# Gathering the smaller slot's expert results during the surplus packs, and adding them first

## The edit

The gathers of a tile get other buffers, and their order changes. Five gathers of the smaller slots, restricted to the base slots by a bound on the index, are issued once the base packs' results have landed and the surplus packs' last weights have been loaded. After the surplus packs' stores come five gathers by `latei`, which holds the smaller slot where it is in the surplus and a number out of range elsewhere (such rows are skipped and the buffer keeps what it has), and then five gathers of the larger slots. VectorE waits for the ten gathers of smaller slots, adds all five tiles of them, and then adds the larger slot's rows tile by tile. Three small operations make `latei` behind the routing.

```
--- before.py
+++ after.py
@@ -94,7 +94,7 @@
         def sems(name, n):
             return [sem(f"{name}{i}") for i in range(n)]
 
-        mem = sb("mem", [P, 53 * PG + 8])
+        mem = sb("mem", [P, 53 * PG])
         tab = sb("tab", [P, T_END])
         ps = ctx.enter_context(nc.psum_tensor("ps", [P, 8, 512], F32))
         psf = ps[:, :, :].rearrange("p b n -> p (b n)")
@@ -220,6 +220,7 @@
         first, shift = cut(1824, NE), cut(1840, NE)
         slotf = sb("slotf", [P, 2, NT])
         sloti = sb("sloti", [P, 2, NT], U32)
+        latef, latei = cut(1970, 2, NT), sb("latei", [P, NT], U32)
         eotf, eoti = sb("eotf", [1, MAXX]), sb("eoti", [1, MAXX], I32)
         npf, npi = sb("npf", [1, 1]), sb("npi", [1, 2], I32)
         gates = page(40.75, 12).rearrange("p (a b) -> p a b", a=4)
@@ -246,7 +247,8 @@
 
         def last_pack(e):
             return (BASE * (e + 1) - 1) // P
-        GY = [[page(34 + 2 * t + a, D) for a in range(2)] for t in range(NT)]
+        GY = [[[page(34 + t, D), page((50, 51, 52, 18 + 4 * l, 19 + 4 * l)[t], D)] for t in range(NT)] for l in range(2)]
+        OUT_OF_RANGE = 65536.0
         SQY = page(44 + 1 / 16, D)
 
         cum_d = nc.dram_tensor("cum_rows", (NT * 2 * SH, P), F32, kind="Internal").ap()
@@ -378,7 +380,7 @@
         PAST_ = [T_GT, T_LT]
 
         def moe_sems():
-            names = "logit score route pos sc".split()
+            names = "logit score route pos sc late".split()
             m = {n: sem(f"s_e_{n}") for n in names}
             m["gat"] = sems("s_e_gat", NT)
             m["last"] = sem("s_e_last")
@@ -607,7 +609,7 @@
                                  ipv[:, :, 2 * DI + a * SG * SN:2 * DI + (a + 1) * SG * SN]
                                  .rearrange("p k (g n) -> g p k n", g=SG)[g]).then_inc(s_wbc, 16)
 
-            sp.wait_ge(ES["gat"][0], 32)
+            sp.wait_ge(ES["gat"][0], 16)
             x_weights(0)
             bc_weights(0)
             x_rows = x_d.rearrange("(t p) n -> t p n", p=P)
@@ -1100,7 +1102,7 @@
                     last.then_inc(s_pre_pe, 1)
 
             fill(6, 7, 320, 192)
-            pe.wait_ge(ES["gat"][0], 32)
+            pe.wait_ge(ES["gat"][0], 16)
             fill(6, 19, 320, 192)
             for t in range(NT):
                 if t >= 1:
@@ -2077,6 +2079,9 @@
                 order(V_.tensor_reduce(eotf[:, :], ended[0:1], AX.X, ALU.add))
                 order(V_.tensor_scalar(eotf[:, :], eotf[:, :], NE - 1.0, None, ALU.min))
                 V_.tensor_copy(eoti[:, :], eotf[:, :]).then_inc(ES["route"], 1)
+                order(V_.tensor_scalar(latef[:, 0, :], slotf[:, 1, :], NE * BASE + 0.5, OUT_OF_RANGE, ALU.is_lt, ALU.mult))
+                order(V_.tensor_tensor(latef[:, 1, :], latef[:, 0, :], slotf[:, 1, :], ALU.add))
+                V_.tensor_copy(latei[:, :], latef[:, 1, :]).then_inc(ES["late"], 1)
 
                 pk, d0 = PK, packs_done(dve, l)
                 order(V_.tensor_reduce(rowno[:, :], tab[:, T_GT:T_GT + P], AX.X, ALU.add))
@@ -2158,17 +2163,14 @@
                     factors_done(6)
 
                 def combine(t):
-                    a, b = GY[t]
-                    dve.wait_ge(ES["gat"][t], (32 if t < NT - 1 else 16) * (l + 1))
-                    order(V_.tensor_tensor(X[:, t, :], X[:, t, :], a, ALU.add))
-                    if t == NT - 1:
-                        dve.wait_ge(ES["last"], 16 * (l + 1))
+                    a = GY[l][t][0]
+                    dve.wait_ge(ES["gat"][t], 16 * (l + 1))
                     if l == 1 and t == NT - 1:
                         for h in range(2):
                             cols = slice(h * D // 2, (h + 1) * D // 2)
-                            V_.tensor_tensor(X[:, t, cols], X[:, t, cols], b[:, cols], ALU.add).then_inc(ES["x2"], 1)
+                            V_.tensor_tensor(X[:, t, cols], X[:, t, cols], a[:, cols], ALU.add).then_inc(ES["x2"], 1)
                         return
-                    V_.tensor_tensor(X[:, t, :], X[:, t, :], b, ALU.add).then_inc(ES["x2"], 1)
+                    V_.tensor_tensor(X[:, t, :], X[:, t, :], a, ALU.add).then_inc(ES["x2"], 1)
 
                 def scaled(t):
                     dve.wait_ge(s_sd, 2 * NT + t + 1)
@@ -2184,6 +2186,9 @@
                                                 AB[:, 1, 1, cc, k:k + 1], ALU.mult, ALU.add)
                     last.then_inc(s_apd, 1)
 
+                dve.wait_ge(ES["last"], 32 * NT * (l + 1))
+                for t in range(NT):
+                    order(V_.tensor_tensor(X[:, t, :], X[:, t, :], GY[l][t][1], ALU.add))
                 for t in range(NT + (2 if l == 0 else 0)):
                     if t < NT:
                         combine(t)
@@ -2516,16 +2521,26 @@
                 pool.wait_ge(ES["route"], 4 * l + 4)
                 trips = trips_of(pool, l)
                 y0 = PACKS // 2 if l == 0 else trips_of(pool, 0) + PACKS
+                y1 = 0 if l == 0 else trips_of(pool, 0) + HELD[4]
+                for j in range(2):
+                    pool.wait_ge(PK["yst"][j], y0 * 16)
+                pool.wait_ge(PK["ldn"][4], (y1 + HELD[4] + 1) * 16)
+                nc.gpsimd.tensor_tensor(mark[:, :], mark[:, :], mark[:, :], ALU.add).then_inc(ES["late"], 1)
+                pool.wait_ge(ES["sc"], 2 * NT * 16 * (l + 1))
+                pool.wait_ge(ES["late"], 2 * l + 2)
+                for t in range(NT):
+                    pool.indirect_dma_start(GY[l][t][1], None, ys_d[0:1 + NE * BASE], bass.IndirectOffsetOnAxis(ap=sloti[:, 1, t:t + 1], axis=0),
+                                            bounds_check=NE * BASE, oob_is_err=False).then_inc(ES["last"], 16)
                 for j in range(2):
                     pool.wait_ge(PK["yst"][j], (trips + y0) * 16)
                 nc.gpsimd.tensor_tensor(mark[:, :], mark[:, :], mark[:, :], ALU.add)
-                pool.wait_ge(ES["sc"], 2 * NT * 16 * (l + 1))
+                pool.wait_ge(ES["last"], 16 * NT * (2 * l + 1))
                 for t in range(NT):
-                    if t == 3:
-                        pool.wait_ge(s_partc, 3 * l + 4)
-                    for a in range(2):
-                        pool.indirect_dma_start(GY[t][a], None, ys_d, bass.IndirectOffsetOnAxis(ap=sloti[:, a, t:t + 1], axis=0))\
-                            .then_inc(ES["last"] if t == NT - 1 and a == 1 else ES["gat"][t], 16)
+                    pool.indirect_dma_start(GY[l][t][1], None, ys_d, bass.IndirectOffsetOnAxis(ap=latei[:, t:t + 1], axis=0),
+                                            bounds_check=ROWS, oob_is_err=False).then_inc(ES["last"], 16)
+                for t in range(NT):
+                    pool.indirect_dma_start(GY[l][t][0], None, ys_d, bass.IndirectOffsetOnAxis(ap=sloti[:, 0, t:t + 1], axis=0))\
+                        .then_inc(ES["gat"][t], 16)
 
             moe(0)
             P_ = nc.gpsimd
```

## What the kernel has to compute

```
for layer in range(2):
    x = x + g1 * mixer(adaln(x, norm1, sh1, sc1))
    x = x + g2 * moe(adaln(x, norm2, sh2, sc2))

def moe(t):                                   # t (640, 1024)
    scores = sigmoid(t @ router_w)            # 16 experts in 4 groups
    ...                                       # best group, then its two best experts; w = their scores / sum
    act = silu(t @ w_gate[e]) * (t @ w_up[e]) * w[e]
    return sum over the token's two e of act @ w_down[e]
```

## Baseline

| what | value |
|---|---|
| median of 3 runs | 1533.47 us |
| profiled execution, own time | 1530.19 us |
| its span | 1528.4 us |
| granted clock of TensorE over the span | 0.985 |
| TensorE busy | 1446.7 us (95%) |
| VectorE busy | 744.4 us (49%) |
| ScalarE busy | 513.1 us (34%) |
| GpSimd busy | 176.8 us (12%) |
| 20 gathers of results: median on GpSimd | 950 ns each |
| stores of pack results, 28: two surplus packs in each layer | 512 KB each |

### Profiler output for the unedited kernel

How to read it: one execution, slowest core, us unless ns; L and a number is a source line. 1 busy time by engine, 2 the same in 40 slices (tenths; PEclk the granted TensorE clock), 3 DMA queues, 4 the chain that set the end, 5 groups by cost and what they waited for, 6 DMA issues and landing times.

```text
span 1528.4 us, 19704 instructions
## 1 busy us (share of the span) xinstructions
PE 1446.7 (95%) x7585; PEld 773.9 (51%) x7585; DVE 744.4 (49%) x1267; ACT 513.1 (34%) x1205; POOL 176.8 (12%) x177
## 2 busy tenths in 40 slices
PE   6999899999989999999999999999999999899992
PEld 4444544444455333386557567567565445633331
DVE  1143566563453343258667667676662033533333
ACT  4112445542121111154483483573660011111111
POOL 0121100000002000020230320410410100200002
PEclk9999999999999999989999999999999999999996
DMA  9601999886058999782343143243174112899995
GB/s 345 250 1 54 344 314 355 270 281 224 8 200 342 407 418 404 310 302 65 119 138 105 61 138 110 69 124 111 41 273 182 58 67 83 351 405 419 407 404 220
DMA packets 129985, 335.47 MB, mean 219 GB/s; under 512 B 8711, under 2 KB 44448, under 8 KB 119648
## 3 DMA queue, kind: packets, MB, share of 16 engines
q1 hardware_dynamic: 109046, 272.11, 48.8%
q0 software_dynamic: 8496, 31.33, 5.5%
q10 hardware_dynamic: 12352, 30.79, 5.1%
HBM read 281.92 MB, written 52.27 MB: 219 GB/s over the span
## 4 chain that ended last, share of the span: by engine, by line
PE 83%; DVE 5%; DMA 4%; ACT 3%; issue 2%; POOL 2%; SPq 1%; POOLq 0%; ACTq 0%; DVEq 0%
PE ps L1021 13%; PE ps L1170 11%; PE ps L1337 9%; PE ps L1226 9%; PE ps L802 7%; PE ps L1042 7%; PE ps L969 5%; PE ps L747 2%; PE ps L1316 2%; DMA mem<-in_mod_w 2%; PE ps L893 2%; PE ps L877 2%; PE ps L1308 2%; PE ps L1005 2%; PE ps L995 1%
## 5 line engine op out<-in xcount | busy, mean ns | idle before, releaser
L1021 PE MATMUL ps<-mem 128*32 128x512 f32 (+1 forms) x1408 | 198.1, 594 | 2.1 <-ACT mem L1526 2.1
L1170 PE MATMUL ps<-mem 128*128 128x320 f32 x616 | 169.9, 433 | 0.6 <-ACT mem L1672 0.6
L1226 PE MATMUL ps<-mem 128*128 128x512 f32 x320 | 144.6, 592 | 0.0
L1337 PE MATMUL ps<-mem 128*128 128x512 f32 x320 | 139.0, 593 | 0.4 <-DVE mem L2314 0.4
L1170 PEld LDWEIGHTS ps<-mem 128*128 128x128 f32 x616 | 115.3, 190 | 46.2 <-ACT mem L1672 0.9
L1021 PEld LDWEIGHTS ps<-mem 128*32 128x32 f32 (+1 forms) x1408 | 59.0, 117 | 123.3 <-issue 123.1
L802 PE MATMUL ps<-mem 128*128 128x512 f32 x240 | 106.6, 601 | 0.6 <-DVE mem L1853 0.6
L1042 PE MATMUL ps<-mem 128*32 128x512 f32 (+1 forms) x704 | 101.9, 595 | 2.9 <-ACT mem L1540 2.9
L1337 PEld LDWEIGHTS ps<-mem 128*128 128x128 f32 x320 | 60.2, 190 | 73.8 <-issue 73.1
L1687 ACT ACTIVATE mem<-mem,small 128x128 f32<-128x128 f32 x320 | 95.1, 390 | 5.5 <-DMA mem<-cum_rows 5.5
L1226 PEld LDWEIGHTS ps<-mem 128*128 128x128 f32 x320 | 59.3, 190 | 65.7 <-issue 65.0
(11 more groups left out here) (359 smaller groups left out, 2048.4 us busy)
## 6 DMA issues: line engine op xcount, KB each, us to landing
mem<-in_mod_w SPq DMA_DIRECT2D x24, 2048.0 KB, 13.0
mem<-in_expert_w_gate SPq DMA_DIRECT2D x40, 1024.0 KB, 10.3
mem<-in_expert_w_up SPq DMA_DIRECT2D x40, 1024.0 KB, 13.5
mem<-in_expert_w_down SPq DMA_DIRECT2D x40, 1024.0 KB, 15.4
mem<-cum_rows SPq DMA_DIRECT2D x40, 512.0 KB, 4.8
slot_results<-mem ACTq DMA_DIRECT2D x28, 512.0 KB, 7.9
mem<-slot_rows ACTq DMA_DIRECT2D x26, 520.0 KB, 9.9
slot_rows<-mem SPq DMA_DIRECT2D x24, 520.0 KB
```

Source lines behind the costliest of these rows:

```text
L1021: last = nc.tensor.matmul(ps[c:c + w, 2 + j, :], XGT[j][:, k, c:c + w], GUW[l][m][:, :, k, :], start=(k == 0), stop=(k == KD - 1))
L1170: last = nc.tensor.matmul(ps[:, bank, 0:HALF], w[:, k, :], x[:, k, :], start=(k == 0), stop=(k == HK - 1))
L1226: last = nc.tensor.matmul(ps[:, ZBANK[t], :], HT[:, k, t * P:(t + 1) * P], WZ[2 * k // KD][:, k % (KD // 2), :], start=(k == 0), stop=(k = ...
L1337: last = nc.tensor.matmul(ps[:, 4 + (n + 1) % 4, :], YT[b][:, k, t * P:(t + 1) * P], w[:, k, :], start=(b == 0 and k == 0), stop=(b == 1 a ...
```

## Timing with the edit

Run time stayed within half a per cent, up by 0.45%.

The changed kernel took 1541.46 us (median of 20 runs, 1535.99 to 1546.56), beside 1533.33 us before. The ratio is 1.0045, 95% interval 1.0036 to 1.0055: slower, above the top of the predicted range. The profiled execution took 1537.92 us with a span of 1536.1 us, 7.7 us over the span of before.

A forecast was written before the change was run, and what follows sets the result against it. The prediction took the ends of the two expert stages as the bound, from the last surplus store over gathers and additions. Layer 0 loses 2.4 us, layer 1 gains 2: 0.4 us slower, 1533.9 us, between 1529 and 1538.5.

The forecast's parts named there:

- The early gathers fall into time in which GpSimd is idle, so they cost nothing on the chain: Ahead of the last surplus store in both layers: five gathers issued early on idle GpSimd add nothing to the chain.
- Skipping rows doesn't shorten the issue: GpSimd behind the last store: ten gathers remain, five nearly empty, each still about 1.26 us to issue.
- The rival, that it would take half: Nearly empty gathers take half the issue time, VectorE starts 3 us sooner per layer, near 1528 us; faster side's chance 0.2.
- Behind the store, layer 0 loses 2.4 us: Layer 0's end: tile 0's transposes start about 4.3 us later, about 2 are won back over five tiles, 2.4 stay lost.
- VectorE's five additions hold tile 0: Layer 0's end: five additions hold VectorE until 666.8 us, so tile 0 is finished at 668 instead of 661.9.
- Layer 1 gains 2 us: Layer 1's end: ten additions run without a wait to 1523.6 us, where the last ended at 1525.7; gain 2 us.
- The output stores follow almost as before: Layer 1's end, behind the last addition: output stores almost unchanged, so the 2 us gain stays.

## Review

### Why the prediction was wrong

Forecast was 1533.9 us, no change that matters, from 1529 to 1538.5; measured was 1541.5 against 1533.3 us, a ratio of 1.0045. The main cause is the one term that the forecast set to zero: the early gathers. In each layer they fetch about 2.5 MB while the surplus packs run, and that kept the DMA engines full just when the last surplus store went out; the gathers of the tail wait until that store has landed.

- **"The early gathers fall into time in which GpSimd is idle, so they cost nothing on the chain": the step that failed.** GpSimd was idle, but the gathers' data were still moving when the store that everything waits for was issued. The store was usable 6.9 us after its issue in layer 0 and 3.9 us in layer 1, where it had been 3.2 and 2.8: 4.8 us. Over all traces, the five with the early gathers had 6.6 to 9.3 us in layer 0 and 3.3 to 4.2 in layer 1; the two without had 3.2 and 4.0 in layer 0 and 2.8 both times in layer 1. Added alone to the kernel before, the early gathers raised the time from 1534.6 to 1539.6 us (ratio 1.0037, 1.0017 to 1.0057); with memsets put in their place in the changed kernel it took 1537.0 us (ratio 1.0011, 0.9993 to 1.0028). In both directions that is about 5 us of the 7 to 8 lost, though the first interval alone spans 2.6 to 8.7 us.
- **Why layer 0 was hit harder.** When the store was issued, the gathers still had 1.27 MB to move in layer 0 and 0.38 MB in layer 1; at the 372 GB/s of 650 to 652 us that is 3.4 and 1.0 us by estimate, about what the stores lost. In layer 0 the small parameters of layer 1 are loaded at the same time: in 646 to 650 us 1094 packets of theirs beside the gathers' 282, the DMA share at 0.90 to 1.04, where the kernel before had 0.10 to 0.28. From 640 us to the store's issue they took 19% of the DMA engines' time, some 1.5 us by estimate; in layer 1 nothing of the kind ran beside the gathers. What the small loads add was not tried apart.
- **How the store waited.** The Trainium skill ("DMA: Bandwidth & Descriptors", section "Queues, rings and completion order") has each DMA engine take turns between queues packet by packet. The trace agrees only in part. From 651 to 653 us 109 packets of the store and 81 of the gathers moved side by side. But from 649 to 651 us, over a microsecond after its issue, the store's queue moved 1 packet beside 187 of the gathers, where the kernel before had moved 54 within 1.4 us of the issue. So here the store mostly stood behind the gathers' data; why it started so late no run shows.
- **Skipping rows doesn't shorten the issue: right.** A nearly empty gather cost GpSimd 1.00 us and 0.30 us between two, where a full one costs 0.96 and 0.30. The rival, that it would take half, did not come about.
- **Behind the store, layer 0 loses 2.4 us: right in size, with one wait missed.** From the usable store to layer 1's first projection product it was 2.8 us longer. Leaving the late gathers out gave 1531.8 us, 9.6 us less than the changed kernel, so these nearly empty gathers are the dearest single part of it; the forecast had counted them, against the full gathers that they replace. The forecast had VectorE's five additions hold tile 0. They do, but TensorE's filler, released by the first larger gather, holds its transposes as long: in the changed kernel VectorE had the rows at 674.0 us and the filler ended at 674.4. With the additions put back tile by tile VectorE had them at 671.6, the filler ended only at 675.8, and the time was no better, 1542.4 us.
- **Layer 1 gains 2 us: half right.** From the first gather to the end of the last addition it took 20.3 us in place of 22.5, as forecast. "The output stores follow almost as before" was wrong: the first four had been issued over 10.1 us and now come within 3.7, and from the last addition to the end it took 4.2 us in place of 2.7. With the additions put back tile by tile the four went out over 7.5 us, and the end took 2.7 us again. Of 2.2 us gained 0.6 are left.
- **Not foreseen and not settled:** 1.5 us between layer 1's first projection product and its last surplus store. In the routing of layer 1 the granted clock of TensorE fell to 0.50 from 1305 to 1308 us, where it was 1.00 in the same work before, and 22 filler instructions took 7.5 us in place of 5.0. Two other traces with the early gathers had such a fall and two had none, and neither trace without them had one, so it can't be put down to the change with certainty.

### What to carry to other kernels

Moving transfers ahead of a critical store isn't free because the issuing engine is idle: look at the DMA share and the bytes in flight at the moment of that store, and try to have the early transfers end before it (this was not tried here). A gather that skips nearly all of its rows costs as much issue time as a full one, so where the rest of a split gather stands at the head of the tail, as here, the split keeps all its issue time there. And where additions are moved closer together, so are the output stores that follow them: count those too.

### What the runs showed of the hardware

- Gathers with nearly all rows out of range still make packets: in 656 to 662 us of the changed kernel its queue showed 576 packets with 0.00 MB, and such a gather landed 2.1 us after its issue (median of ten; 3.1 the longest). The Trainium skill ("DMA: Bandwidth & Descriptors", section "Anatomy of one DMA — SWDGE (gpsimd) path") gives a fixed part of about 2.0 us to any such transfer; the trace agrees.
- In the kernel without the late gathers VectorE's additions ran when the last store became usable. There the first gather behind the store took GpSimd 1.90 us in layer 0 and 1.89 in layer 1, in place of 0.96, and its 128x1 addition 0.98 and 1.19 us in place of 0.19. Other gathers beside such additions took 0.96 us, so the additions alone don't explain it.
- A shorter filler in a wait gives back less than it frees: behind five filler products in place of 19 at the head of tile 0, eight transposes took 1.97 us at a granted clock of 0.50, and 1.04 behind the long filler. Of 3.6 us freed 1.1 were left, in one trace each.
